# A mixture-of-experts stage whose weight loads are queued in another order, with one pair of extra blocks moved two steps forward

## The chip, the cores and the metric

The kernel runs on one core of a Trainium2 chip. The metric is the device time of one execution in microseconds; the median of three runs of the kernel before is 830.15 us (829.72 to 831.86).

## What is computed

One step of a hybrid decoder layer for 512 prompt tokens and 64 sample tokens with 1024 features, all in float32: a convolution branch and a sparse-attention branch are merged and projected, and then a mixture of 32 experts follows. Only the last part bears on the change:

```python
g_star = argmax(xf @ w_rg + b_rg)                       # one of 4 groups
top_v, top_i = top_k(logits of the 8 experts of that group, 2)
w_tok = softmax(top_v) * p_grp[g_star]
hid = silu(xf @ w_gate[e]) * (xf @ w_up[e])             # 1024 -> 128, per chosen expert e
y   = sum over the two experts of w_tok * (hid @ w_down[e])   # 128 -> 1024
x   = x + y;  then a final RMSNorm
```

Each expert has three matrices of 512 KB (w_gate, w_up, w_down), 48 MB for all 32. Each of the 576 tokens goes to two experts, so 1152 token rows of 4 KB are computed.

## The kernel before

Before the experts, the kernel sorts the 1152 rows into blocks of 64 rows, one block per expert, and writes the list of rows of each block to the tile slots_of. Experts with more than 64 rows need further blocks: numbers 32 to 35 are the extra blocks of the usual case. The experts' work is a loop of NUSUAL = 18 steps, numbered 0 to 17 here, and each step does two blocks side by side. The global STEPS (L136) says which pair of blocks each step takes: step p takes blocks 2*STEPS[p] and 2*STEPS[p]+1. In the code x counts the blocks in the order of the steps: step p has x = 2p and 2p+1.

One step on the engines:

- GpSimd gathers its 128 rows from DRAM into a tile xe (rows_in, an indirect DMA, L1064), four steps ahead, and writes the results back (rows_out, L1069).
- TensorE, in the order of its queue: gates_ups(p) (L2534, 32 products against w_gate and w_up), downs(p-1) (L2550, 8 products against w_down of the step before), hidden(p) (a transpose, L2540), turn(p+2) (8 transposes of gathered rows, L2524). gates_ups(p) waits on s_we of both homes, downs(p) on s_wd.
- ScalarE and VectorE do the silu, the product and the copies between them.

**Homes.** The weights of an expert lie in a home: one buffer for gate and up, one for down. There are 11 homes (HOMES_W, AHEAD = 11). home_w(x) gives the home of a block: block number modulo 11 for blocks 0 to 31, and homes 0, 1, 2, 3 for the extra blocks 32, 33, 34, 35. in_home(x) lists the earlier x in the same home; its last entry is the one whose use has to end before the load for x may start. Homes by step, in the kernel before:

| step | 0 | 1 | 2 | 3 | 4 | 5 | 6 | 7 | 8 | 9 | 10 | 11 | 12 | 13 | 14 | 15 | 16 | 17 |
|---|---|---|---|---|---|---|---|---|---|---|---|---|---|---|---|---|---|---|
| blocks | 0,1 | 2,3 | 4,5 | 6,7 | 8,9 | 10,11 | 12,13 | 32,33 | 14,15 | 16,17 | 18,19 | 34,35 | 20,21 | 22,23 | 24,25 | 26,27 | 28,29 | 30,31 |
| homes | 0,1 | 2,3 | 4,5 | 6,7 | 8,9 | 10,0 | 1,2 | 0,1 | 3,4 | 5,6 | 7,8 | 2,3 | 9,10 | 0,1 | 2,3 | 4,5 | 6,7 | 8,9 |

The buffers lie in shared memory areas, and a profile row names the area: gate and up of homes 0, 1, 7, 8 are in "keep", of 2, 3, 4, 5 in "arena", of 6 in "xT", of 9 and 10 in "mgT"; the down buffers of homes 6 and 7 are in "xT", that of 8 in "keep".

**The loads.** SyncE's queue asks for all weights, one after the other. The first 11 experts (x = 0 to 10) are asked for before the loop; the last of them are gate and up of homes 7 and 8 and down of home 8, which stand behind waits on s_scat (all token rows written to DRAM, L775) and on s_xe[0] and s_xe[1] (the gathers of steps 0 and 1 have landed, L777). The other 25 follow after s_eid (the routing result) in a loop over x, in the order of use (L822 to L827): gate and up of x, then down of x-2. next_gate_up(x) first waits in freed(x, 1) until TensorE has done gates_ups of the step that used the home last; next_down(x) waits in freed(x, 3) for its downs. A wait holds everything behind it in the queue. The extra blocks are conditional: the routing lets an expert with exactly one extra block have it in the home where its weights already lie, and then no load is issued, and SyncE only counts the semaphore up (the Else branch); next_gate_up still goes through freed, and it reads four values for an extra block (L784, L785) where a usual one reads one (L789).

Of the kernel before, what the change touches and what calls it, by code (L numbers as in the profile page):

```python
# [132 lines left out]
NPAIR = NBLK // 2  # L133
NUSUAL = NE // 2 + 2
AHEAD = 11
STEPS = list(range(7)) + [16, 7, 8, 9, 17] + list(range(10, 16))  # L136
MAX_OVER = 2 * T // BR
NOWHERE = 65536.0

# [1 line left out]
def build(nc, a):  # L141
    o = a["outs"]
    with ExitStack() as ctx:
        def sem(name):
            return ctx.enter_context(nc.semaphore(name))
# [265 lines left out]
        def blocks_of(p):  # L411
            return STEPS[p] if p < NUSUAL else p

# [4 lines left out]
        HOMES_W = len(gu_homes)  # L418
# [5 lines left out]
        def block_of(x):  # L424
            return 2 * blocks_of(x // 2) + x % 2

        def home_w(x):

            over = block_of(x) - NE
            return (block_of(x) if over < 0 else AHEAD + over if x < 2 * NUSUAL else x) % HOMES_W  # L430

        def in_home(x):
            return [y for y in range(x) if home_w(y) == home_w(x)]
# [84 lines left out]
        s_xe = [sem(f"s_xe{s}") for s in range(4)]  # L518
# [57 lines left out]
        def more_blocks(eng):  # L576

            n = 2 * NUSUAL - NE
            return eng.value_load(eid[0:1, n:n + 1], min_val=0, max_val=NE)
# [41 lines left out]
        def _(sp):  # L621
# [104 lines left out]
            def gate_up(x, e=None):  # L726
                for n, name in enumerate(("w_gate", "w_up")):
                    sp.dma_start(wgu[home_w(x)][:, n:n + 1, :, :].rearrange("p e k f -> p e (k f)"),  # L728
                                 a[name][0, expert_of(x) if e is None else e].rearrange("e (p k) f -> p e (k f)", p=P)).then_inc(s_we[home_w(x)], 16)

            def down(x, e=None):
                sp.dma_start(wdn[home_w(x)].unsqueeze(1), a["w_down"][0, expert_of(x) if e is None else e].rearrange("e f n -> f e n")).then_inc(s_wd[home_w(x)], 16)
# [40 lines left out]
            down(6)  # L773
            down(7)
            sp.wait_ge(s_scat, 16 * NT)  # L775
            for p in range(2):
                sp.wait_ge(s_xe[p], 16)  # L777
            gate_up(7)
            gate_up(8)
            down(8)  # L780
# [1 line left out]
            def over(x):  # L782
                n = block_of(x) - NE
                used = sp.value_load(eid[0:1, n:n + 1], min_val=0, max_val=NE)  # L784
                at = sp.value_load(eid[0:1, N_OVER + n:N_OVER + n + 1], min_val=0, max_val=NE - 1)  # L785
                return used, bass.ds(at, 1)

            def placed(x):
                at = sp.value_load(eid[0:1, 2 * N_OVER + x:2 * N_OVER + x + 1], min_val=0, max_val=NE - 1)  # L789
                return None, bass.ds(at, 1)  # L790

            def freed(x, what):
                take(sp, J_MOE + 4 * (in_home(x)[-1] // 2) + what)
# [3 lines left out]
            def next_gate_up(x):  # L797
                asked[x] = used, e = over(x) if block_of(x) >= NE else placed(block_of(x))
                freed(x, 1)
                if used is None:  # L800
                    gate_up(x, e)
                    return
                sp.nop(nofuse=True)
                with sp.If(used < NE):
                    gate_up(x, e)
                with sp.Else():
                    sp.sem_inc(s_we[home_w(x)], 32)

            def next_down(x):
                used, e = asked[x]  # L810
                freed(x, 3)
                if used is None:
                    down(x, e)
                    return
                sp.nop(nofuse=True)
                with sp.If(used < NE):
                    down(x, e)
                with sp.Else():
                    sp.sem_inc(s_wd[home_w(x)], 16)

            sp.wait_ge(s_eid, 3)
            for x in range(HOMES_W, 2 * NUSUAL):  # L822
                next_gate_up(x)
                if x - 2 >= HOMES_W:
                    next_down(x - 2)
            next_down(2 * NUSUAL - 2)
            next_down(2 * NUSUAL - 1)  # L827
            more = more_blocks(sp)
            with sp.If(more < NE):
                sp.wait_ge(s_eid, ALL_OWNERS)  # L830
                for x in range(2 * NUSUAL, 2 * NPAIR):
                    _, e = over(x)
# [1841 lines left out]
```

## Time and profile before

| | |
|---|---|
| median of 3 runs | 830.15 us |
| profiled execution, device time | 829.96 us |
| its span, first to last instruction | 828.2 us |
| TensorE busy | 767.1 us (93%) |
| mean granted TensorE clock | 0.983 of full |
| moved over the span | 127.80 MB read, 20.61 MB written |
| the experts' loop on TensorE | about 654 to 796 us |

A row of the timeline gives start, duration, engine, line, operation, tiles and count; a bracket gives the idle time before it and what ended it. SPq is SyncE's queue. A DMA's time "to landing" runs from its issue to its completion. Rates are of the core's 16 DMA engines together.

### The profile page before, as it was taken

How to read it: one execution, taken by the hardware profiler on the slowest of the kernel's cores; microseconds unless marked ns; L12 is line 12 of the kernel's file. 1: busy time of each engine (PE TensorE's matmuls, PEld its weight loads, DVE VectorE, ACT ScalarE, POOL GpSimd, SP SyncE). 2: the span in 40 equal slices, each digit the busy share in tenths (PEclk: the TensorE clock that was granted, in tenths of full speed). 3: DMA queues.
4: the chain of work that ended last, by engine and by line, in shares of the span. 5: the costliest groups of instructions: out<-in, count | busy, mean ns of one | idle time of the engine just before them, and what ended most of it. 6: DMA issues, size and time to landing. Idle time of an engine off the chain costs nothing.

```text
span 828.2 us, 11728 instructions
## 1 busy us (share of the span) xinstructions
PE 767.1 (93%) x4533; PEld 537.9 (65%) x4533; DVE 372.8 (45%) x810; ACT 204.0 (25%) x437; POOL 169.2 (20%) x268
## 2 busy tenths in 40 slices
PE   5999999999899989999999999999997999788674
PEld 3657778878666667777767777764456855454431
DVE  2201999894588868103036532223146522121106
ACT  3000112131466641215245430001121122111113
POOL 2338548030000024000025210010000222121100
PEclk9999999999999999999999999999999999999977
DMA  9686546178000025521235279306216775999836
GB/s 310 165 36 189 150 103 159 46 224 257 1 1 2 1 64 144 181 73 51 77 93 163 80 188 360 124 12 268 102 60 246 240 261 165 388 408 407 354 148 236
DMA packets 91378, 135.32 MB, mean 163 GB/s; under 512 B 29493, under 2 KB 64465, under 8 KB 90159
## 3 DMA queue, kind: packets, MB, share of 16 engines
q1 hardware_dynamic: 75599, 97.74, 35.6%
q0 software_dynamic: 11104, 32.71, 13.6%
q10 hardware_dynamic: 4616, 4.08, 1.6%
q8 instruction: 38, 0.62, 0.3%
q14 instruction: 21, 0.17, 0.1%
HBM read 127.80 MB, written 20.61 MB: 179 GB/s over the span
## 4 chain that ended last, share of the span: by engine, by line
PE 79%; DMA 7%; DVE 6%; SPq 4%; issue 2%; ACT 1%; ACTq 0%; DVEq 0%; POOL 0%; POOLq 0%
PE ps L1995 18%; PE ps L2187 15%; PE ps L2455 7%; PE ps L2019 5%; PE ps L2534 5%; PE ps L2095 4%; DMA keep<-w_up 2%; PE ps L2230 2%; PE ps L2550 2%; DMA mgT<-w_up 2%; PE ps L2205 2%; PE ps L2218 2%; SPq L728 2%; DMA arena<-yscratch 2%; PE ps L2479 1%
## 5 line engine op out<-in xcount | busy, mean ns | idle before, releaser
L2187 PE MATMUL ps<-xT,keep 128*128 128x288 f32 x512 | 126.9, 407 | 0.8 <-ACT h L1250 0.5
L2187 PEld LDWEIGHTS ps<-xT,keep 128*128 128x128 f32 x512 | 96.5, 190 | 27.4 <-ACT h L1250 0.9
L1995 PE MATMUL ps<-xT,arena 128*128 128x288 f32 x384 | 95.6, 408 | 1.1 <-DVE keep L1536 1.1
L1995 PEld LDWEIGHTS ps<-xT,arena 128*128 128x128 f32 x384 | 72.1, 190 | 20.7 <-issue 1.3
L1443 DVE SCALAR_TENSOR_TENSOR cv<-keep,cv 128x512 f32<-128x512 f32 x120 | 83.7, 746 | 1.4
L2455 PE MATMUL ps<-arena,xT 128*128 128x512 f32 x128 | 57.0, 597 | 0.0
L2534 PE MATMUL ps<-keep,mgT 128*64 128x256 f32 x224 | 39.7, 407 | 7.9 <-DMA keep<-w_up 5.5
L2019 PE MATMUL ps<-mgT,xT 128*128 128x512 f32 (+1 forms) x128 | 43.9, 502 | 0.0
L1024 POOL TENSOR_SCALAR keep<-keep,pmod 128x64 f32<-128x64 f32 x16 | 7.8, 505 | 176.3 <-PE ps L2230 120.0
L2455 PEld LDWEIGHTS ps<-arena,xT 128*128 128x128 f32 x128 | 23.6, 190 | 27.2 <-issue 27.1
L1069 POOL DMA_INDIRECT yscratch<-cv,slots_of x18 | 18.0, 1001 | 108.7 <-PE ps L2524 78.1
L2534 PE MATMUL ps<-arena,mgT 128*64 128x256 f32 x224 | 31.0, 400 | 8.7 <-DMA arena<-w_up 7.1
L1931 DVE TENSOR_TENSOR arena<-ps,cv 128x128 f32<-128x128 f32 x18 | 5.3, 292 | 74.1 <-ACT cv L1339 74.1
L2019 PEld LDWEIGHTS ps<-mgT,xT 128*128 128x128 f32 x128 | 24.5, 193 | 18.5 <-issue 15.7
L1321 ACT ACTIVATE keep<-h 128x1024 f32<-128x1024 f32 (+1 forms) x5 | 5.3, 1058 | 125.0 <-DVE h L1745 73.6
L2534 PEld LDWEIGHTS ps<-keep,mgT 128*64 128x64 f32 x224 | 23.6, 147 | 16.7 <-issue 8.3
L1188 ACT ACTIVATE arena<-ps,arena 128x128 f32<-128x128 f32 (+3 forms) x64 | 32.9, 528 | 0.8
L1171 ACT ACTIVATE mgT<-ps 128x288 f32<-128x288 f32 x32 | 13.1, 410 | 79.9 <-PE ps L2187 79.9
L1995 PE MATMUL ps<-cv,keep 128*128 128x288 f32 x128 | 32.4, 407 | 0.0
L1339 ACT ACTIVATE cv<-ps 128x128 f32<-128x128 f32 x18 | 5.0, 277 | 108.4 <-PE ps L2534 108.4
L2534 PEld LDWEIGHTS ps<-arena,mgT 128*64 128x64 f32 x224 | 19.8, 143 | 15.8 <-issue 7.5
L1552 DVE TENSOR_REDUCE arena<-ps 128x2 f32<-128x768 f32 (+3 forms) x24 | 25.0, 1042 | 10.5 <-PE ps L2208 10.5
(437 smaller groups left out, 1323.4 us busy)
## 6 DMA issues: line engine op xcount, KB each, us to landing
keep<-w_in SPq DMA_DIRECT2D x16, 512.0 KB, 3.9
arena<-w_down SPq DMA_DIRECT2D x15, 512.0 KB, 12.6
arena<-w_gate SPq DMA_DIRECT2D x13, 512.0 KB, 5.9
arena<-w_up SPq DMA_DIRECT2D x13, 512.0 KB, 7.9
keep<-w_gate SPq DMA_DIRECT2D x12, 512.0 KB, 11.0
keep<-w_up SPq DMA_DIRECT2D x12, 512.0 KB, 13.4
h<-x_prompt SPq DMA_DIRECT2D x8, 512.0 KB, 5.8
arena<-w_in SPq DMA_DIRECT2D x8, 512.0 KB, 8.7
```

The costliest lines, as they stand in the source:

```text
L728: sp.dma_start(wgu[home_w(x)][:, n:n + 1, :, :].rearrange("p e k f -> p e (k f)"), a[name][0, expert_of(x) if e is None else e].rearrange( ...
L1069: pool.indirect_dma_start(a["yscratch"][0:2 * T, :], bass.IndirectOffsetOnAxis(ap=slots_of[:, 1, blocks_of(p):blocks_of(p) + 1], axis=0), ...
L1188: nc.scalar.activation(x.prob[:, g, k], x.scores[:, g, k], ACT.Exp, bias=x.stat(0)[:, g, b:b + 1], accum_out=x.stat(1)[:, g, b:b + 1]).the ...
L1443: V.scalar_tensor_tensor(cv[:, c, 0:SEQ], aP[:, c, k:k + SEQ], wdw[:, c, k:k + 1], cv[:, c, 0:SEQ], ALU.mult, ALU.add).then_inc(s_tap[c], 1)
L1552: V.tensor_reduce(x.stat(0), x.by_branch(x.scores), AX.X, ALU.max, negate=True).then_inc(s_max, 1)
L1995: last = mm(tokens(j)[:, b, :], weights(k), halves(x[:, k, :])[:, b, :], start=k == 0, stop=k == n_k - 1)
L2019: last = mm(slot(j)[:, lo:hi], xT[:, k, i * P:(i + 1) * P], wkv[:, k, lo:hi], start=k == 0, stop=k == KD - 1)
L2095: last = mm(strides_at(out[g])[:, lo:hi], w1_row[x][r, :], XT[r, x, lo:hi], start=x == 0, stop=x == 15)
L2187: last = mm(out[:, 0:half], wmg[n // 2 % 3][:, k, :], xT[:, k, (n % 2) * half:(n % 2 + 1) * half], start=k == 0, stop=k == KD - 1, skip_gr ...
L2205: mm(x.scores[:, g, b * x.nk:(b + 1) * x.nk], qrot[hd, x.c, qc], kT[hd, br, 0:x.nk], start=b == 0, stop=False, skip_group_check=True)
L2455: last = mm(slot(j)[:, 0:512], xT[:, k, i * P:(i + 1) * P], wo[half][:, k, :], start=k == 0, stop=k == KD - 1, skip_group_check=True)
L2534: last = mm(slot(j + 1)[u * BR:(u + 1) * BR, 0:2 * F], xeT[p % 2][:, k, u * BR:(u + 1) * BR], wgu[home_w(2 * p + u)][:, :, k, :], start=k ...
```

## The change

Three edits.

- STEPS: the pair of blocks 34 and 35 moves from step 11 to step 9, and the pairs of blocks 16 to 19 move one step back. Blocks 32 and 33 stay at step 7.
- SyncE waits for the gather of step 0 only before it asks for homes 7 and 8.
- The 25 later loads are no longer asked for in the order of x, but sorted by the x that frees the home: gate and up at in_home(x)[-1], down at in_home(x)[-1] + 2.

```diff
-STEPS = list(range(7)) + [16, 7, 8, 9, 17] + list(range(10, 16))
+STEPS = list(range(7)) + [16, 7, 17] + list(range(8, 16))
...
             sp.wait_ge(s_scat, 16 * NT)
-            for p in range(2):
-                sp.wait_ge(s_xe[p], 16)
+            sp.wait_ge(s_xe[0], 16)
             gate_up(7)
             gate_up(8)
             down(8)
...
             sp.wait_ge(s_eid, 3)
-            for x in range(HOMES_W, 2 * NUSUAL):
-                next_gate_up(x)
-                if x - 2 >= HOMES_W:
-                    next_down(x - 2)
-            next_down(2 * NUSUAL - 2)
-            next_down(2 * NUSUAL - 1)
+            asks = [(in_home(x)[-1], x, next_gate_up) for x in range(2 * NUSUAL) if in_home(x)]
+            asks += [(in_home(x)[-1] + 2, x, next_down) for x in range(2 * NUSUAL) if in_home(x)]
+            for _, x, ask in sorted(asks, key=lambda one: one[:2]):
+                ask(x)
```

Worked out from the code, the first asks of the kernel before are gu11, gu12, gu13, d11, gu14, d12, gu15, d13, gu16, ... (gu for gate and up, d for down, the number is x), where gu14 waits for gates_ups(5), gu15 for gates_ups(6), and gu16 only for gates_ups(1). After the change they are, with the step whose gates_ups or downs frees the home:

| freed by step | asks in the new order |
|---|---|
| 0 to 5 | gu11 gu12 d11 gu13 d12 gu16 d13 gu17 d16 gu20 d17 gu21 d20 gu22 d21 gu23 d22 gu24 d23 gu25 (5) gu14 (5) d24 |
| 6 to 8 | gu15 (6) d25 (5) d14 (5) gu18 (6) d15 (6) gu26 (7) d18 (6) gu27 (7) gu19 (8) d26 (7) d27 (7) gu30 (8) d19 (8) |
| 9 to 12 | gu28 gu29 d30 d28 gu31 d29 gu32 d31 gu33 d32 gu34 d33 gu35 d34 d35 |

In this order x = 18, 19 are blocks 34, 35 at step 9, in homes 2 and 3; home 3 is used by x = 16 (block 14) at step 8. In the kernel before, blocks 34 and 35 are x = 22, 23 at step 11, and home 3 is used before them by x = 16 at step 8 as well. x = 20 to 23 are blocks 16 to 19.

## Rows read from the trace of the kernel before

**Rows 1.** The page's part 2: busy tenths and GB/s in 40 slices of 20.7 us.

```profile
DMA  9686546178000025521235279306216775999836
GB/s 310 165 36 189 150 103 159 46 224 257 1 1 2 1 64 144 181 73 51 77 93 163 80 188 360 124 12 268 102 60 246 240 261 165 388 408 407 354 148 236
```

**Rows 2.** Waits of SyncE's queue, 640 to 829: total us, times, longest us.

```profile
SPq L803 <- PE ps L2534: 26.6, 2, 22.3
...
SPq L777 <- DMA keep<-xscratch,slots_of: 18.4, 1, 18.4
```

**Rows 3.** Busy time by stretch; the last three columns are PEclk, DMA share, GB/s.

```profile
664.00:698.00 34.00, 34.00 (x259) 19.63 (x253) 9.33 (x16) 7.87 (x17) 10.14 (x10) 1.00 0.56 196
698.00:712.00 14.00, 10.20 (x76) 6.39 (x74) 3.33 (x5) 2.43 (x5) 4.05 (x4) 0.95 0.97 319
720.00:770.00 50.00, 40.96 (x298) 26.32 (x296) 10.84 (x18) 8.83 (x18) 11.96 (x12) 0.97 1.03 409
```

**Rows 4.** Timeline of TensorE, the gates_ups of steps 1, 2, 8 and 17.

```profile
660.78 3.67 PE L2534 MATMUL ps<-arena,mgT 128*64 128x256 f32 x32
667.26 3.67 PE L2534 MATMUL ps<-arena,mgT 128*64 128x256 f32 x32
709.92 5.36 PE L2534 MATMUL ps<-arena,mgT 128*64 128x256 f32 x32 [3.80 <-DMA arena<-w_up]
...
786.05 0.66 PE L2534 MATMUL ps<-keep,mgT 128*64 128x256 f32 x1 [2.49 <-DMA mgT<-w_up]
791.00 1.90 PE L2550 MATMUL ps<-xT,arena 128*64 128x512 f32 x8
```

**Rows 5.** Timeline of SyncE's queue around the asks for extra blocks.

```profile
666.53 31.02 SPq L732 DMA_DIRECT2D arena<-w_down  x3
698.31 0.34 SPq L728 DMA_DIRECT2D arena<-w_gate  x1
...
713.61 2.28 SPq L732 DMA_DIRECT2D xT<-w_down  x2
717.33 0.34 SPq L728 DMA_DIRECT2D arena<-w_gate  x1
...
718.44 0.57 SPq L732 DMA_DIRECT2D keep<-w_down  x1
```

**Rows 6.** Source line L728, gate and up loads: who waited for them (us, times).

```profile
  PE ps L2534: 18.7, 9
```

**Rows 7.** Source line L728, the up load asked for at 698.7 and its gate load.

```profile
L728 SPq DMA_DIRECT2D arena<-w_up x1: 372/372/372, 698.7 to 698.7; - x1
DMA to landing us min/median/max: 5.9/6.3/6.8
```

**Rows 8.** Source line L732, down loads from 640 on: time to landing.

```profile
DMA to landing us min/median/max: 3.5/16.5/18.6
```

**Rows 9.** Bytes of the gathers' and scatters' queue q0: 666 to 698, 698 to 720, 720 to 770.

```profile
q0 software_dynamic: 1400, 3.36, 30.6%
...
q0 software_dynamic: 616, 1.33, 15.5%
...
q0 software_dynamic: 1728, 2.01, 11.2%
```

**Rows 10.** Source line L1064, the gathers of steps 0 and 1, and all 18 (last row).

```profile
L1064 POOL DMA_INDIRECT keep<-xscratch,slots_of x1: 1102/1102/1102, 644.7 to 644.7; - x1
DMA to landing us min/median/max: 4.6/4.6/4.6
...
L1064 POOL DMA_INDIRECT keep<-xscratch,slots_of x1: 996/996/996, 646.1 to 646.1; - x1
DMA to landing us min/median/max: 5.2/5.2/5.2
...
DMA to landing us min/median/max: 3.3/7.3/10.3
```

**Rows 11.** Timeline of TensorE: the transposes of step 1's rows.

```profile
653.86 1.04 PE L2524 MATMUL ps<-ident,keep 128*128 128x128 f32 x8
```

## Prediction

> **What bounds the kernel now.** I read the page's slices first, then the waits of SyncE's queue, then the stretches and the timelines of the experts' loop. The slices [rows 1] show the loop in the last eight: the DMA rate is 165 GB/s in the slice around 690 us, and 388, 408, 407, 354 in the four after it. So the loads of the weights are late in the loop after a stretch in which the DMA engines had little to do. The waits name the place [rows 2]: L803, the nop of an extra block, stood for 26.6 us in two waits, the longer 22.3 us. It is gu14: it waits for gates_ups(5), while gu16 and many behind it could have gone after gates_ups(1). The timeline [rows 5] shows the same: three w_down loads from 666.53 over 31.02 us, and the next w_gate only at 698.31. No w_gate stands between them, so blocks 32 and 33 need no load in this run. From 698 on TensorE waits for weights: 18.7 us in nine waits [rows 6]. A step that waits for nothing takes 6.48 us (660.78 to 667.26 [rows 4]), and the loop's last gates_ups begins at 786.05 [rows 4], where steps of 6.48 would have had it at 660.78 + 16 x 6.48 = 764.5. The loop has thus 21.6 us that better supply could give back. Of DMA capacity the stretch 664 to 698 left (409 - 196) x 34 us = 7.2 MB unused [rows 3], which at 409 GB/s is 17.7 us.
>
> One more reading decides the forecast. In [rows 5] the two w_down loads in "xT" from 713.61 are d19 and d20, the keep<-w_down at 718.44 is d21, and the w_gate at 717.33 between them is gu23 by the order of the asks. So block 35 has to be loaded in this run, while block 34 (gu22, between d19 and d20) has not.
>
> **The order of the asks.** It adds no instruction and removes none; SyncE issues the same 22 experts, and the four extra asks with their nops stand later, where their step is nearly done. From 666.5 on, when downs(0) lets d11 go [rows 5], each step frees two homes, that is 6 loads of 0.524 MB in 6.48 us, 485 GB/s before gathers, over the 409 that the DMA engines reach [rows 3]. So the queue is backed up from there and the engines stay busy. Steps 1 to 8 find their weights, and gates_ups(8) begins at 660.78 + 7 x 6.48 = 706.1, in place of 709.92 [rows 4]. What is late next is the extra block.
>
> **The extra blocks at step 9.** Block 35 lies in home 3, and step 8 uses home 3 as well. gu19 may be asked for only when gates_ups(8) is done, about 709.8, and gates_ups(9) would begin at 712.6. Between them the load must pass all that is queued. In the kernel before two steps' work lay between them (gu23 after step 8, needed at step 11). I count what SyncE asks for from 666.5 up to and with gu19: d11 to d25 with 2 + 1 transfers for each of eleven experts less gu11, gu12 (29), then gu26, gu27 and gu19 (6), together 35 transfers or 18.4 MB. Gathers and scatters share the engines: 3.36 MB in 666 to 698, and of the 1.33 MB in 698 to 720 all, as eight steps' results and the rows up to step 13 pass by then [rows 9]; with some of the next stretch I take 4.8 MB. What is left of gu12 at 666.5 I put at 0.3 MB. The sum, 23.5 MB at 409 GB/s [rows 3], is 57.4 us. To it come 0.7 us for the thin queue at the start (319 GB/s in the first 14 us after the pause [rows 3], of which I take a small part, for the queue fills in one step here) and 2.2 us between a transfer's last byte and its landing (3.5 us for a lone load [rows 8] less 1.3 of transfer). Step 9 then begins at 666.5 + 57.4 + 0.7 + 2.2 = 726.8, a wait of 14 us. That queued loads come in turn is read from [rows 8]: median 16.5 and at most 18.6 us to landing, against 3.5 for one alone.
>
> The Trainium skill, DMA: Bandwidth & Descriptors, section Queues, rings and completion order, says that on each DMA engine descriptors are consumed in ring order; the trace agrees, as the 16.5 us of the median down load stand beside 3.5 us for a lone one.
>
> **After it.** Queued behind gu19 are d26, d27 and gu30, and then d19, which waits for downs(8), behind gates_ups(9) in TensorE's queue. SyncE therefore stands still for part of the wait. d19 goes out 7.1 us into step 9 (5.36 + 1.8), and downs(9) wants it 11.8 us in: 3.5 us to land alone [rows 8], so 0 to 1 us of wait, and I take 0. From there to gu35 21 transfers (11.0 MB) and some 2.3 MB of rows follow, 32.5 us at 409, so they land about 42 us into step 9, and step 17 wants them 52.5 us in. So steps 10 to 17 run at 6.48 us: 8 x 6.48, plus 1.7 for the low clock after the long wait (5.36 against 3.67 for the same 32 products [rows 4]), less 1.0 because step 16 turns no rows (1.04 each [rows 11]), is 52.5 us. Step 17 begins at 726.8 + 52.5 = 779.3. There 1.45 us fall away as well: after its wait the last gates_ups took 4.95 us (786.05 to 791.00) against 3.5 [rows 4]. The end comes 786.05 - 779.3 + 1.45 = 8.2 us earlier. What follows (write back, sums, final norm) is the same work.
>
> **One gather in place of two.** The wait at L777 ended with gather 1, 646.1 + 5.2 = 651.3; gather 0 landed at 644.7 + 4.6 = 649.3 [rows 10]. SyncE starts 2.0 us earlier. Queued behind the wait are only gu7, gu8, d8; after them SyncE stands at s_eid as before, and d11 waits for downs(0), so the 2 us become DMA idle time shortly before 666.5. On the other side gather 1 now shares the engines with them. It is wanted at 653.86 [rows 11]; at the longest time of any gather, 10.3 us [rows 10], it lands at 656.4, which costs 2.5 us at step 1; at 7.3 us it lands at 653.4 and costs nothing. Any such cost is covered by the 14 us before step 9, whose end is set by the loads. Bounds -2 to +2.5, taken as 0; the cover lasts as long as step 9's wait is over 2.5 us.
>
> **Sum.** 829.96 - 8.2 = 821.8 us in terms of the profiled execution (span 828.2, and 1.76 around it); the median of the runs, 830.15, lies 0.2 above it.
>
> **Rivals.**
> - *The backlog is gone when gu19 is asked for.* Then it lands as the up load of 698.7 did, 6.8 us after its issue [rows 7]: asked for at 711.3, it gives step 9 at 718.2, 8.6 us earlier than above, total 813.2. For it: the engines might catch up, since no home is freed by step 6 for a load. Against: by count 3.5 MB are still queued at 706, and gu26, gu27 go ahead of it.
> - *No wait at step 9* (block 35 needs no load, or the edit is otherwise without this effect): steps of 6.48 to the end give step 17 at 763.5, total 806. Against it stands the w_gate at 717.33.
> - *Two more steps wait for weights behind step 9*, since SyncE was held at d19 and the engines ran dry: steps limited by supply took (786.05 - 709.92)/9 = 8.5 us [rows 4], so 2 x 2.0 and some of the clock again, 4.5 us, total 826.3. Against: ten us of slack by the count.
> - *The loads run below 409 GB/s, and the wait at step 9 eats all.* This is the case that ends slower. The deciding point is step 9 at 735.1, that is 23.5 MB in 66 us, 356 GB/s. At 319 GB/s, the rate of 698 to 712 [rows 3], they take 73.7 us, step 9 begins at 742.5 and the total is 837.5. For it: the mix has twice the gather bytes per us of 720 to 770 [rows 9]. Against: that slow stretch began with an empty queue, and 408 GB/s stood in the slice after it [rows 1]. Between the two, at about 358 GB/s, step 9 begins at 735 and the total is 830, no change.
>
> The Trainium skill, DMA: Bandwidth & Descriptors, section Where 436 GB/s comes from, holds that for transfers between HBM and SBUF the HBM side binds at about 358 GB/s per core. By it the last rival's middle case would come true. The trace speaks against it here, as the core moved 409 GB/s over 50 us.
>
> **How the numbers follow.** Wait of about 14 us at step 9, total 817 to 826: 0.62. Backlog gone: 0.14. No wait: 0.03. More waits behind: 0.11. Rate near 358, no change: 0.05. Rate near 319, slower: 0.05. The likeliest gives 821.8. The range takes in the case without backlog below and that with more waits and part of the slower rates above: 812.5 to 829.0. About 0.3% (2.5 us) is what can be told from no change. Faster by more: 0.62 + 0.14 + 0.03 + most of 0.11 = 0.88; same 0.07; slower 0.05.
>
> **What would show it.** In the changed kernel: no w_gate gap from 666 to 698, and near 400 GB/s from 670 to 725; SyncE's longest wait in the loop at d19 and not at a nop; gates_ups(1) to (8) 6.48 us apart; one wait of TensorE at L2534 of about 14 us that ends near 727 with a w_up in "arena"; then steps of 6.48 us to the end; q0's transfers as before. The prediction is wrong if the wait at step 9 is under 8 or over 20 us, if step 7 waits (its nops stand behind a full queue), or if waits appear in steps 10 to 17.

## The result and the profile after

| | before | after |
|---|---|---|
| median of 8 runs | 829.47 us | 827.29 us |
| ratio, 95% interval | | 0.9972, 0.996 to 0.9983 |
| profiled execution | 829.96 us, span 828.2 | 827.26 us, span 825.5 |

The change makes the kernel 0.28% faster, which is within the 0.3% that I had set as no change. I had forecast 821.8 us, a gain of 8.2 us in terms of the profiled execution; it is 2.7 us there and 2.2 us between the medians. The gain is a third of the forecast.

The waits of TensorE and of SyncE's queue in the changed kernel, 640 to 829 us (total, times, longest); they answer to [rows 2] and [rows 6], with the line numbers three lower from here on (L2531 is gates_ups, L2547 downs, L2521 turn, L806 the count-up in the Else branch of gate and up, L814 the wait that a conditional down's ask ends with):

```profile
PE ps L2531 <- DMA arena<-w_up: 12.4, 1, 12.4
PE ps L2531 <- SPq L806: 4.7, 1, 4.7
```

```profile
SPq L814 <- PE ps L2547: 22.3, 2, 17.3
```

Nine waits of 18.7 us together have become two of 17.1 us. The pause of 22.3 us at the nop of block 32 is gone; in its place SyncE stands 17.3 us at the down load of block 35. Where the two waits lie is in TensorE's timeline, which answers to [rows 4] (start, duration, idle before and what ended it). These are the gates_ups of steps 1, 7, 8, 9 and 11, and the first of the 32 products of step 17:

```profile
661.30 3.67 PE L2531 MATMUL ps<-arena,mgT 128*64 128x256 f32 x32
...
705.25 5.31 PE L2531 MATMUL ps<-keep,mgT 128*64 128x256 f32 x32 [4.72 <-SPq L806]
...
713.35 3.67 PE L2531 MATMUL ps<-arena,mgT 128*64 128x256 f32 x32
...
732.27 5.45 PE L2531 MATMUL ps<-arena,mgT 128*64 128x256 f32 x32 [12.38 <-DMA arena<-w_up]
...
747.00 3.67 PE L2531 MATMUL ps<-keep,mgT 128*64 128x256 f32 x32
...
785.45 0.40 PE L2531 MATMUL ps<-keep,mgT 128*64 128x256 f32 x1 [0.43 <-issue]
```

Step 7 waits for a count that SyncE was late to give; step 9 waits for gate and up of block 35 and begins at 732.27, not at 726.8. From there to step 17 it is 53.2 us, against 52.5 in the working, and that step begins 40.05 us before the span ends (825.5 - 785.45), against 42.15 before.

SyncE's queue in the changed kernel, with the loads around both places (start, duration; I read a DMA instruction of over half a microsecond as one that was held by a full queue); it answers to [rows 5]:

```profile
694.67 0.34 SPq L728 DMA_DIRECT2D mgT<-w_gate  x1
695.10 1.49 SPq L728 DMA_DIRECT2D mgT<-w_up  x1
696.69 1.50 SPq L732 DMA_DIRECT2D keep<-w_down  x1
698.95 0.34 SPq L728 DMA_DIRECT2D mgT<-w_gate  x1
699.39 2.43 SPq L728 DMA_DIRECT2D mgT<-w_up  x1
703.38 2.19 SPq L732 DMA_DIRECT2D mgT<-w_down  x2
713.68 0.35 SPq L728 DMA_DIRECT2D keep<-w_gate  x1
...
718.63 0.33 SPq L728 DMA_DIRECT2D arena<-w_gate  x1
719.06 0.40 SPq L728 DMA_DIRECT2D arena<-w_up  x1
...
739.74 0.33 SPq L732 DMA_DIRECT2D oT<-w_down  x1
```

The load that goes out at 699.39 is gu25, wanted at step 12. It was held for 2.43 us, and the counts for blocks 32 and 33, which step 7 wanted at 700.5, stand behind it, that of block 33 also behind d24 at 703.38. gu19 goes out at 718.63, 1.6 us after the end of gates_ups(8), and lands 13.1 us after its second instruction.

The DMA engines by stretch in the changed kernel (the last three columns are PEclk, DMA share, GB/s), which answers to [rows 3]:

```profile
664.00:698.00 34.00, 33.92 (x259) 19.86 (x257) 9.04 (x15) 7.65 (x16) 10.18 (x10) 1.00 0.96 368
667.00:673.00 6.00, 6.00 (x48) 3.43 (x46) 1.80 (x3) 1.22 (x3) 2.04 (x2) 1.00 0.76 208
673.00:710.00 37.00, 32.21 (x237) 19.54 (x237) 8.75 (x14) 6.49 (x13) 10.17 (x10) 0.95 1.03 412
712.00:720.00 8.00, 7.88 (x60) 4.83 (x58) 2.18 (x5) 2.18 (x5) 2.03 (x2) 1.00 0.97 359
724.00:732.00 8.00, 0.00 (x0) 0.00 (x0) 0.00 (x0) 0.00 (x0) 0.00 (x0) 0.50 1.00 403
736.00:740.00 4.00, 4.00 (x30) 2.20 (x27) 0.56 (x2) 1.40 (x3) 0.00 (x0) 1.00 0.01 4
```

The pause is filled, 368 GB/s where 196 were. Two things stand out: the slow stretch 667 to 673 at its head, and the hole at 736 to 740, when SyncE stands at the down load behind step 9. The wait of 724 to 732 has the clock at 0.50 of full.

### The profile page after: what moved, and what is told of

It is laid out like the page before. It is cut to its first block, busy times and chain, and to the rows that moved or that the text cites. A ratio compares the mean times of both kernels' runs of the same rounds, so it can differ in the third digit from the quotient of the medians.

```text
span 825.5 us, 11728 instructions
## 1 busy us (share of the span) xinstructions
PE 764.8 (93%) x4533; PEld 534.1 (65%) x4533; DVE 372.9 (45%) x810; ACT 204.2 (25%) x437; POOL 169.1 (20%) x268
## 4 chain that ended last, share of the span: by engine, by line
PE 83%; DVE 6%; DMA 5%; SPq 2%; issue 2%; ACT 1%; ACTq 0%; POOL 0%; DVEq 0%; POOLq 0%
PE ps L1992 18%; PE ps L2184 15%; PE ps L2452 7%; PE ps L2531 7%; PE ps L2016 5%; PE ps L2092 4%; PE ps L2547 3%; PE ps L2227 2%; PE ps L2202 2%; PE ps L2215 2%; DMA arena<-yscratch 2%; DMA arena<-w_up 2%; PE ps L2476 2%; PE ps L2521 1%; PE ps L2288 1%
## 5 line engine op out<-in xcount | busy, mean ns | idle before, releaser
L1992 PEld LDWEIGHTS ps<-xT,arena 128*128 128x128 f32 x384 | 72.1, 190 | 20.7 <-issue 1.4
L2531 PE MATMUL ps<-keep,mgT 128*64 128x256 f32 x224 | 38.3, 399 | 5.1 <-SPq L806 4.7
L2531 PE MATMUL ps<-arena,mgT 128*64 128x256 f32 x224 | 31.2, 401 | 12.4 <-DMA arena<-w_up 12.4
L2016 PEld LDWEIGHTS ps<-mgT,xT 128*128 128x128 f32 x128 | 24.0, 190 | 18.4 <-issue 14.8
L2531 PEld LDWEIGHTS ps<-arena,mgT 128*64 128x64 f32 x224 | 18.7, 145 | 20.9 <-issue 13.8
L2531 PEld LDWEIGHTS ps<-keep,mgT 128*64 128x64 f32 x224 | 22.6, 144 | 13.3 <-issue 6.6
```

The source lines that it names most:

```text
L1992: last = mm(tokens(j)[:, b, :], weights(k), halves(x[:, k, :])[:, b, :], start=k == 0, stop=k == n_k - 1)
L2016: last = mm(slot(j)[:, lo:hi], xT[:, k, i * P:(i + 1) * P], wkv[:, k, lo:hi], start=k == 0, stop=k == KD - 1)
L2531: last = mm(slot(j + 1)[u * BR:(u + 1) * BR, 0:2 * F], xeT[p % 2][:, k, u * BR:(u + 1) * BR], wgu[home_w(2 * p + u)][:, :, k, :], start=k ...
```

## The experiments

Two theories were put against each other. **Q**: a wait for weights ends when what was queued ahead of them has passed the DMA engines. **H**: it is set by when the home comes free and when SyncE then gets to ask. All kernels were compared with the kernel before on the same chip.

**Each edit by itself: the order alone.** The changed kernel with the old step list and both gather waits:

```diff
-STEPS = list(range(7)) + [16, 7, 17] + list(range(8, 16))
+STEPS = list(range(7)) + [16, 7, 8, 9, 17] + list(range(10, 16))
...
-            sp.wait_ge(s_xe[0], 16)
+            for p in range(2):
+                sp.wait_ge(s_xe[p], 16)
```

> The asks sorted by the step that frees the home, but block 35 stays at step 11 and both gathers are waited for. Theory Q (a wait is set by the transfers queued ahead of the load that is needed, served at some 370 GB/s): steps 8 to 13 run at 6.48 us, but homes 2 and 3 are now freed at step 11 and wanted again at step 14, with a full queue (17 to 19 us) ahead of blocks 24 and 25; the wait of 10 to 15 us moves to step 14 and the time stays within 2 us of the changed kernel, 826 to 829 us. Theory H (the cost of the changed kernel is that home 3 is wanted at once after its release at step 8): with three steps between them no long wait, 817 to 821 us.

827.46 us, ratio 0.9979 (0.9968 to 0.9991). TensorE's timeline of that kernel, the gates_ups of steps 8, 13 and 14:

```profile
713.71 3.67 PE L2532 MATMUL ps<-arena,mgT 128*64 128x256 f32 x32
...
746.11 3.67 PE L2532 MATMUL ps<-keep,mgT 128*64 128x256 f32 x32
763.85 5.64 PE L2532 MATMUL ps<-arena,mgT 128*64 128x256 f32 x32 [11.20 <-DMA arena<-w_up]
```

Step 7 waits 5.2 us for its count here too. Steps 8 to 13 run at 6.48 us, and then 11.2 us are lost at step 14, whose homes 2 and 3 were released at step 11. From step 11 to step 14 it is three steps, 19 us, and the wait is nearly as long as the one at step 9 of the changed kernel, whose home was used in the step just before. The ratio is that of the whole change: the move of the extra blocks moves the long wait from step 14 to step 9 and gains nothing by itself. H had 817 to 821 here.

**The steps alone.** The kernel before with the new list:

```diff
-STEPS = list(range(7)) + [16, 7, 8, 9, 17] + list(range(10, 16))
+STEPS = list(range(7)) + [16, 7, 17] + list(range(8, 16))
```

> Only the step list is changed; the asks stay in the order of use. The pause of the loads from 666 to 698 stays as before, and step 9 now wants block 35, asked for only after gates_ups(8) in an otherwise almost empty queue. Q: some 4 us more at step 9 and at the steps behind it, since nothing can be asked ahead while SyncE waits for step 8; 833 to 839 us. H: a full wait of over 7 us at step 9, the rest as before; 836 to 840 us. Both: slower than before.

835.84 us, ratio 1.0078 (1.0049 to 1.0108), slower. Step 9 waits 2.3 us, neither the 7 and more of H nor the some 4 of Q, and step 11 waits 4.3, which were 0 there before. The first row is SyncE's, the up load of block 35:

```profile
716.23 0.38 SPq L728 DMA_DIRECT2D arena<-w_up  x1
...
720.61 5.21 PE L2534 MATMUL ps<-arena,mgT 128*64 128x256 f32 x32 [2.26 <-DMA arena<-w_up]
...
740.60 5.36 PE L2534 MATMUL ps<-keep,mgT 128*64 128x256 f32 x32 [4.28 <-DMA keep<-w_up]
```

In an almost empty queue the up load of block 35 landed after 4.3 us and cost 2 us; the loss is that SyncE asks for nothing else while it waits for step 8 (the stretch 712 to 730 moved 246 GB/s, against 410 in the kernel before).

**The gather wait alone.** The kernel before with one line changed:

```diff
-            for p in range(2):
-                sp.wait_ge(s_xe[p], 16)
+            sp.wait_ge(s_xe[0], 16)
```

> The kernel before with the single edit of the gather wait. Both theories: SyncE asks for homes 7 and 8 some 2.3 us earlier, step 1 is on time, and the pause from 666 to 698 is as before; no difference, within 0.15% of before.

830.41 against 830.25 us, ratio 1.0 (0.9987 to 1.0014). SyncE's wait there is 16.2 us in place of 18.4, and that is worth nothing.

**The counts of step 7 early.** The changed kernel, with the asks for blocks 32 and 33 (x = 14, 15) moved ahead of down 23:

```diff
+            asks.sort(key=lambda one: one[:2])
+            at = lambda x, ask: next(n for n, one in enumerate(asks) if one[1:] == (x, ask))
+            asks.insert(at(23, next_down), asks.pop(at(14, next_gate_up)))
+            asks.insert(at(23, next_down), asks.pop(at(15, next_gate_up)))
...
```

> The asks for blocks 32 and 33 (which only count the semaphore up) stand two experts earlier, ahead of down 23, so that the full queue no longer holds them. Both theories: the wait of 4.7 us at step 7 goes, step 8 begins at 706 to 707 instead of 713.4. Q: step 9 still begins at 730 to 732, because the same 23.5 MB stand ahead of block 35; TensorE's wait there grows to 16 to 19 us and the time stays at 826 to 827.5 us. H (step 9 was late because its load was asked for late, at 718.6): asked for 7 us earlier, 820 to 822 us.

828.3 us, ratio 0.9989 (0.9975 to 1.0002); the profiled execution 826.22. The wait at step 7 is gone, and the one at step 9 has grown by as much:

```profile
699.36 3.67 PE L2535 MATMUL ps<-keep,mgT 128*64 128x256 f32 x32
705.82 3.67 PE L2535 MATMUL ps<-arena,mgT 128*64 128x256 f32 x32
731.24 5.06 PE L2535 MATMUL ps<-arena,mgT 128*64 128x256 f32 x32 [18.89 <-DMA arena<-w_up]
```

gates_ups(8) ends 7.5 us earlier than in the changed kernel and gu19 goes out at 714.26, 4.4 us earlier, yet step 9 begins only 1.0 us earlier. H is refuted here: it had 820 to 822. The median lies 0.8 us above what Q gave. The wait at step 7 was covered: taking it away gives nothing that the runs can tell. The first load of gu19 in SyncE's queue:

```profile
714.26 0.33 SPq L728 DMA_DIRECT2D arena<-w_gate  x1
```

**Block 35 ahead of blocks 22 and 23.** The changed kernel, with gu19 ahead of gu26:

```diff
+            asks.sort(key=lambda one: one[:2])
+            at = lambda x, ask: next(n for n, one in enumerate(asks) if one[1:] == (x, ask))
+            asks.insert(at(26, next_gate_up), asks.pop(at(19, next_gate_up)))
...
```

> Gate and up of block 35 are asked for ahead of those of blocks 22 and 23 (homes 0 and 1, needed at step 13). Q: 2.1 MB less stand ahead of it, 5 to 6 us at 370 to 409 GB/s; step 9 begins at 726 to 728 and the time is 821 to 823 us. H: it is asked for at 717.3 instead of 718.6 and nothing else changes for it; 825 to 827 us.

822.47 us, ratio 0.9914 (0.988 to 0.9947). The gate and up loads of two experts, 1.05 MB each, stand behind it now. gu19 itself goes out 1.7 us earlier (716.97, the first row), and step 9 begins 7.1 us earlier, 0.8 us before the earliest that Q gave:

```profile
716.97 0.35 SPq L728 DMA_DIRECT2D arena<-w_gate  x1
...
725.19 6.01 PE L2534 MATMUL ps<-arena,mgT 128*64 128x256 f32 x32 [5.67 <-DMA arena<-w_up]
```

**Both moves together.**

> The two moves of the earlier runs together: counts of blocks 32 and 33 ahead of down 23, and block 35 ahead of blocks 22 and 23. Q: no wait at step 7, block 35 asked for at 710; it has 12 to 14 us of queue ahead, so step 9 begins at 723 to 725 and the time is 820 to 822.5 us, at most 2 us better than block 35 first alone. H: asked for 7 us earlier than there, so step 9 begins 7 us earlier, 815 to 816 us.

821.99 us, ratio 0.99 (0.9875 to 0.9925). gu19 goes out at 710.52 in place of 716.97, and step 9 does not begin earlier:

```profile
710.52 0.35 SPq L728 DMA_DIRECT2D arena<-w_gate  x1
...
726.29 5.80 PE L2536 MATMUL ps<-arena,mgT 128*64 128x256 f32 x32 [13.25 <-DMA arena<-w_up]
```

Asked for at 711.0, the up load took 15.2 us to land; asked for at 717.4 in the run before, 7.6 us. With the same bytes ahead the arrival is within 1.1 us of the same time, 725.2 and 726.3, though one ask is made 6.5 us before the other. It came 1.3 us later than Q's 723 to 725; H had 815 to 816 us for the total.

**Four experts less in the queue.** The changed kernel, where the loads for x = 22 to 25 are left out and only counted, so that steps 11 and 12 compute with stale weights:

```diff
+                if x in range(22, 26):
+                    sp.sem_inc(s_we[home_w(x)], 32)
+                    return
...
+                if x in range(22, 26):
+                    sp.sem_inc(s_wd[home_w(x)], 16)
+                    return
```

> The changed kernel without the loads of x = 22 to 25 (12 transfers, 6.3 MB, the experts of steps 11 and 12, whose results are then computed with other experts' weights; their semaphores are counted up in place of the loads). Theory Q (waits set by what is queued ahead): no full queue any more, so step 7 does not wait, and gate and up of block 35 pass an almost empty queue: step 9 begins 8 to 9 us after gates_ups(8) ends, near 718 to 720, with a wait of 5 to 7 us instead of 12.4. Steps 9 to 17 as before, total 813 to 815 us. Theory H (the wait at step 9 is that of home 3 freed at step 8, whatever stands in the queue): wait stays over 10 us, total 818 us or more.

816.13 us, ratio 0.984 (0.9817 to 0.9864), 1.1 us above what Q gave. No wait at step 7. The rows of gates_ups(8), of the loads of block 35 and of gates_ups(9):

```profile
705.52 3.67 PE L2537 MATMUL ps<-arena,mgT 128*64 128x256 f32 x32
...
711.80 0.33 SPq L728 DMA_DIRECT2D arena<-w_gate  x1
712.23 0.38 SPq L728 DMA_DIRECT2D arena<-w_up  x1
...
720.19 5.13 PE L2537 MATMUL ps<-arena,mgT 128*64 128x256 f32 x32 [8.13 <-DMA arena<-w_up]
```

With the shorter queue there remain 8.1 us (Q had 5 to 7), of which 7.8 are the landing of the up load asked for at 712.2; one step cannot hide them. It is not a floor of the step list, though. In the run with the steps alone the same load was asked for 0.3 us after the end of gates_ups(8), against 2.6 us here, and landed in 4.3 us against 7.8, and step 9 waited 2.3 us. The two differences, 2.3 and 3.5 us, are the 5.8 us between the two waits. Here gate and up of blocks 22 and 23, 2.1 MB, had still gone out ahead of it from 705.5 to 709.1. So H has a share, 2 to 8 of the 12 to 19 us; the rest is queue.

**Block 35 at step 10, asks by release.** The list with the extra pair one step later, and the early counts:

```diff
-STEPS = list(range(7)) + [16, 7, 17] + list(range(8, 16))
+STEPS = list(range(7)) + [16, 7, 8, 17] + list(range(9, 16))
```

> Blocks 34 and 35 at step 10 in place of 9, the asks sorted by release as in the changed kernel, with the counts of blocks 32 and 33 early. Theory Q (the load of block 35 lands when what was queued ahead has passed): it still lands near 731, so the wait of 18.9 us at step 9 becomes one of some 12 us at step 10, one step's work later; 820 to 822 us. Theory H (two steps between release and use are what is needed): 815 us or less.

822.28 us, ratio 0.9913 (0.9895 to 0.9931). The time lies 0.3 us above Q's 820 to 822. The load arrives when it did with the pair at step 9 (731.24), and one step more is done by then:

```profile
731.74 5.54 PE L2535 MATMUL ps<-arena,mgT 128*64 128x256 f32 x32 [12.41 <-DMA arena<-w_up]
```

**Asks by due time.** The remedy that Q suggests is a shorter queue. An ask gets its place in the order by the later of two times, when its home comes free and when 11 blocks (a down: 7) are left to its use. Only the order changes; SyncE has no wait of its own for the second time. With the pair at step 10:

```diff
-            asks = [(in_home(x)[-1], x, next_gate_up) for x in range(2 * NUSUAL) if in_home(x)]
-            asks += [(in_home(x)[-1] + 2, x, next_down) for x in range(2 * NUSUAL) if in_home(x)]
+            asks = [(max(in_home(x)[-1], x - 11), x, next_gate_up) for x in range(2 * NUSUAL) if in_home(x)]
+            asks += [(max(in_home(x)[-1] + 2, x - 7), x, next_down) for x in range(2 * NUSUAL) if in_home(x)]
```

> Blocks 34 and 35 at step 10 (two steps after block 14 frees home 3), and an ask is sorted by the later of two times: when its home comes free, and 11 blocks (down: 7) before its use, so that no load is asked for much ahead of need and the queue stays short. Q: queue of 6 to 9 us instead of 17; no wait at step 7, 0 to 4 us at step 10, none behind it; 815 to 818 us, faster than both kernels. H (home 3's release is what counts): two steps give 9 us, the load wants 13; a wait of 3 to 5 us at step 10, 817 to 820 us. A rival to both (the DMA engines' total work binds): waits return in the last steps, over 820 us.

811.89 us, ratio 0.9786 (0.9762 to 0.981), 3 us below the lowest that I had expected. One wait for weights is left in the loop. At 3.7 us it lies in what Q gave (0 to 4) and in what H gave (3 to 5), so this run does not tell them apart; that the engines' total work binds, the third theory, is refuted.

```profile
721.86 5.36 PE L2531 MATMUL ps<-arena,mgT 128*64 128x256 f32 x32 [3.74 <-DMA arena<-w_up]
```

**The same rule with the steps of the change.** Only the two key lines, extra pair at step 9:

> The rule that asks for no load more than 11 blocks ahead of its use, with the steps of the changed kernel (blocks 34 and 35 at step 9). Q: the queue ahead of block 35 is shorter than with asks by release, but its release still leaves one step: wait of 8 to 10 us at step 9, 819 to 822 us, 8 us behind the same rule with step 10. H (the steps don't matter once the queue is short): 812 to 814 us.

820.42 us, ratio 0.988 (0.9863 to 0.9898), as Q had it; the wait at step 9, 11.5 us, is longer than its 8 to 10:

```profile
724.82 5.94 PE L2531 MATMUL ps<-arena,mgT 128*64 128x256 f32 x32 [11.53 <-DMA arena<-w_up]
```

8.5 us behind the rule with step 10. H's reading, that the steps don't matter, falls too.

**The rule with the old steps** (extra pair at step 11; 9 blocks ahead for gate and up, 7 for down):

> The rule by due time (9 blocks ahead) with the steps of the kernel before (blocks 34 and 35 at step 11). Q: no wait at steps 7 to 13, a short one (0 to 4 us) at step 14, where homes 2 and 3 released at step 11 are wanted again; 811 to 816 us, so most of what order alone lost at step 14 (11.2 us) comes back. H: the wait at step 14 stays near 11 us, 825 us or more.

814.42 us, ratio 0.9815 (0.9789 to 0.9841). The wait at step 14 is 6.1 us, above the 0 to 4 expected and well under the 11.2 of asks by release:

```profile
752.20 5.42 PE L2531 MATMUL ps<-arena,mgT 128*64 128x256 f32 x32 [6.11 <-DMA arena<-w_up]
```

**Rule, step 10, and block 35 first.** One ask moved against the kernel of 811.89 us:

```diff
+            asks.insert(at(26, next_gate_up), asks.pop(at(21, next_gate_up)))
```

> The due rule with blocks 34 and 35 at step 10, and gate and up of block 35 asked for ahead of those of block 22. Theory Q: 1.05 MB less stand ahead of it, 2.6 us, and SyncE reaches it about 1.5 us earlier; step 10 begins near 718 to 719 with 0 to 1 us of wait in place of 3.7 and at full clock, 806 to 809 us. Theory H (release at step 8 sets it): SyncE reaches it 1.5 us earlier and gains that alone, 810 to 811 us.

810.88 us, ratio 0.977 (0.9749 to 0.9792). Step 10 begins 4.2 us earlier, after a wait of 0.5 us and at full clock, as Q had it:

```profile
717.69 3.67 PE L2534 MATMUL ps<-arena,mgT 128*64 128x256 f32 x32 [0.49 <-DMA arena<-w_up]
...
746.40 3.67 PE L2534 MATMUL ps<-arena,mgT 128*64 128x256 f32 x32 [2.04 <-DMA arena<-w_up]
```

The profiled execution is 3.2 us shorter than that of the kernel without the move (807.32 against 810.53), but the intervals of the two ratios overlap, and the median lies above Q's 806 to 809 and within H's 810 to 811; a gain over it is not shown. Block 35's first load went out 3.3 us earlier (708.20 against 711.47), more than the 1.5 that both theories had, so this pair of runs parts them only weakly. The runs that do are those with the counts early, with block 35 first, and with both. A small wait is now at step 14.

## Why the prediction was wrong, point by point

- *What bounds the kernel before*: right. The pause at the nop of block 32 was the cause of the late loads. With it filled the stretch went from 196 to 368 GB/s, and the order alone has no wait at steps 8 to 13.
- *Block 35 is loaded, home 3 makes one long wait at step 9, d19 holds SyncE, and no weights are late behind it*: right. The wait ends with a w_up in "arena", SyncE's longest wait for TensorE is at the down load, and steps 10 to 16 follow at 6.48 us. Step 17 lost a further 0.7 us against the working (53.2 against 52.5), 0.43 of them in a short idle time ahead of it, and the rest of the program gave back 2.1 us where 1.45 were counted. So 8.2 - 5.5 - 0.7 + 0.65 is the 2.7 us that came. That the wait at step 9, 12.4 us, comes near the 14 of the forecast is luck: TensorE was ready for step 9 at 719.9 and not at 712.6, mostly because of the wait at step 7 and the low clock after it, and the load was 5.5 us late.
- **The step that failed is the sum in "The extra blocks at step 9"**: 57.4 + 0.7 + 2.2 us from 666.5 gave 726.8; step 9 began at 732.27. The changed kernel's queues between 666.7 and 732.3 (packets, MB, share of the engines):

```profile
q1 hardware_dynamic: 5502, 20.04, 78.9%
q0 software_dynamic: 2304, 5.08, 19.7%
```

  25.1 MB moved, where I had counted 23.5: 5.1 of rows in place of 4.8, and 20.0 of loads in place of 18.7, since loads behind gu19 already pass while its last bytes land. The mean was 384 GB/s, not 409. The term that was sized wrong by most is the 0.7 us for the thin queue at the head: six microseconds at 208 GB/s are (409 - 208) x 6 = 1.2 MB, 2.9 us. The stretch 712 to 720 at 359 adds 1.0 us, while SyncE had asked for little between 705 and 713. Less the 0.7 that were counted, that is 3.2 us. The bytes above my count, 1.6 MB, are 3.9 us at 409; about 2.2 of them are the landing time that I had already added, which leaves 1.7. Together 4.9 of the 5.5 us. How the rest divides stays open, and this division is worked out from one execution.

  The reason that I gave for the slow head does not hold either. The queues from 667 to 673:

```profile
q1 hardware_dynamic: 332, 1.22, 75.5%
q0 software_dynamic: 5, 0.02, 0.8%
```

  From 666.73 to 671.04 SyncE had asked for six loads, 3.1 MB, so there was more to move than the 1.24 MB that went. The engines were busy for 0.76 of the time and slow at it. The other kernels with asks by release moved 214 to 279 GB/s in these six microseconds. Why stays open.
- *Steps 1 to 8 find their weights*: wrong. Step 7 waited 4.7 us for a count behind a full queue and ran at the low clock after it. I had named it among the signs that the prediction is wrong and given it no price. It cost next to nothing: without it step 9 began 1.0 us earlier, and the ratio was 0.9989 against 0.9972, with intervals that overlap. The loads, not TensorE, set when step 9 begins.
- *The gather wait*: right, ratio 1.0.
- *The rivals*. None came true as written. The case of loads below 409 GB/s has the right mechanism at a smaller size: step 9 came 5.5 us late, the lower mean rate and the bytes above the count together, of the 8.3 that were needed to eat the gain. The backlog was not gone, and nothing waited behind step 9.
- A row that I had read would have come nearer. [rows 3] has 319 GB/s in the 14 us after a pause, and I took 409 from the stretch with a deep queue. With the whole of that stretch's deficit, (409 - 319) x 14 = 1.3 MB or 3.1 us, the sum would have been 729.2, still 3.1 us short.

The Trainium skill, DMA: Bandwidth & Descriptors, section Where 436 GB/s comes from, has the HBM side bind at about 358 GB/s for such loads; the stretch 673 to 710 of the changed kernel moved 412 GB/s over 37 us, so it did not bind here.

## What to carry to other kernels

A load queue served in order has a second cost besides bandwidth: all that is asked for ahead of an urgent load stands in its way, here a wait of 12 to 19 us where a shorter queue left 8.1 and an almost empty one 2.3. When homes come free at different times, sort the asks by the later of release and a bounded distance ahead of use: with the extra pair at step 9 that gave 0.988 in place of 0.9972, at step 10 0.9786 in place of 0.9913, and at step 11 0.9815 in place of 0.9979. And place work so that a home's release and its next use lie apart by more than the landing time. Before crediting a wait removed, ask what later wait covers it: the 4.7 us at step 7 were worth nothing that the runs can tell.

## What the runs showed of the hardware

- Most of SyncE's DMA instructions take 0.33 to 0.43 us. In the rows of 695 to 703 above, with 412 GB/s moving, the up and down loads took 1.5 to 2.4 us each and the gate loads still 0.34; that a full queue holds them is my reading. An up load asked for into such a queue took 15.2 us to land (both moves together). A semaphore count that needs no DMA is held behind them all the same: 4.7 us at step 7, and none once the counts stood two experts earlier.
- The engines moved 208 GB/s from 667 to 673 at a busy share of 0.76, nearly all of it weight loads, and 412 GB/s from 673 to 710 at 1.03, a quarter of it rows (3.87 of 15.2 MB). The slower stretch had the simpler mix; its cause is not shown.
- In the 12.4 us wait the granted clock was 0.50 in the stretch 724 to 732, and the 32 products after it took 5.45 us against 3.67. The Trainium skill, TensorE: Matmul & The Clock Gate, section What's actually happening, says that the clock has two levels, 1.2 and 2.4 GHz; the trace agrees, 0.50 of full is the lower one. Across the waits of 3.7 to 18.9 us at steps 9 to 14 in these runs the same products took 5.06 to 6.01 us, with no order by the length of the wait.
